# A four-layer decoder step on one core: the residual kept with features on partitions, and the layer norm done by matmul sums inside the next stage

### What does this kernel compute?

```
x = layer_norm(DN_ALPHA * x + h, ln_g[i, 0], ln_b[i, 0])      # h: the mixer's output
f = peer(x, w_q[i], keys_a[i], keys_b[i], u[i], v[i])
x = layer_norm(DN_ALPHA * x + f, ln_g[i, 1], ln_b[i, 1])

def layer_norm(x, g, b):                                       # over the 1024 features
    mu = x.mean(-1); var = square(x - mu).mean(-1)
    return (x - mu) * rsqrt(var + 1e-5) * g + b
```

### What does the change do?

The residual becomes `x_T`, features on partitions, and stays so. `residual_norm` and the two phases of transposes are gone. A new helper `norm` gives seven pieces, which are put into the blocks of the next stage: `project_in` of the next layer does the norm after the experts, `peer` the norm after the mixer, and a last phase does the final norm, transposes and stores. The mean and the mean square are matmuls with a 128 by 128 matrix of 1/1024 (`mean_w`), 8 f32 matmuls of 320 columns each, whose result stands on all partitions. `project_out` takes the weights as stationary operand and does a matmul of 256 and one of 64 columns for each of 24 pairs, as the v blocks do. Gains and offsets are loaded once and lie as columns in `ln_T`. The offset is added to `x_T` on POOL (L280 of the changed kernel); `x_hi` gets it as ACT's bias. The first three raw blocks are loaded in `project_out`; blocks 0 and 1 join those of POOL; the residual is written to DRAM in one DMA after the 16th query block.

The helper's pieces, DVE first, then ACT, PE and POOL:

```diff
+        def centre(dve, s):
+            for e in range(2):
+                f = slice(4 * e, 4 * e + 4)
+                nc.vector.scalar_tensor_tensor(out=x_T[:, f, 0:PROMPT], in0=x_T[:, f, 0:PROMPT],
+                                               scalar=ALPHA * y_scale,
+                                               in1=ps[:, 2 * e:2 * e + 2, :].rearrange("p a (b t) -> p (a b) t", b=2),
+                                               op0=ALU.mult, op1=ALU.add)
+                nc.vector.scalar_tensor_tensor(out=x_T[:, f, PROMPT:T], in0=x_T[:, f, PROMPT:T],
...
+                                               op0=ALU.mult, op1=ALU.add).then_inc(s.n_sum, 1)
+            dve.wait_ge(s.n_mean, 1)
+            for m in range(KT // 2):
+                two = x_T[:, 2 * m:2 * m + 2, :]
+                mean = ps[:, 5, 0:T].rearrange("p (o t) -> p o t", o=1).to_broadcast([128, 2, T])
+                nc.vector.tensor_tensor(two, two, mean, ALU.subtract).then_inc(s.n_cen, 1)
+
+        def scaled(dve, s, low=True):
+            dve.wait_ge(s.n_std, 1)
+            nc.vector.reciprocal(sd[:], sd[:]).then_inc(s.n_rs, 1)
+            dve.wait_ge(s.n_rs, 1)
+            for k in range(KT + 2):
+                if k < KT:
+                    nc.vector.scalar_tensor_tensor(out=x_T[:, k, :], in0=x_T[:, k, :], scalar=gain(k), in1=sd[:],
+                                                   op0=ALU.mult, op1=ALU.mult).then_inc(s.n_w, 1)
+                if k >= 2 and low:
+                    dve.wait_ge(s.n_hi, k - 1)
+                    nc.vector.scalar_tensor_tensor(out=x_lo[:, k - 2, :], in0=x_T[:, k - 2, :], scalar=shift(k - 2),
...
+        def squares(act, s):
+            for m in range(KT // 2):
+                act.wait_ge(s.n_cen, m + 1)
+                nc.scalar.activation(sq[:, 2 * m:2 * m + 2, :], x_T[:, 2 * m:2 * m + 2, :], ACT.Square
+                                     ).then_inc(s.n_sq, 1)
+
+        def deviation(act, s):
+            act.wait_ge(s.n_var, 1)
+            nc.scalar.activation(sd[:], ps[:, 6, 0:T], ACT.Sqrt, bias=y_eps[:, which:which + 1]).then_inc(s.n_std, 1)
+
+        def high(act, s, dst=x_hi):
+            for k in range(KT):
+                act.wait_ge(s.n_w, k + 1)
+                nc.scalar.activation(dst[:, k, :], x_T[:, k, :], ACT.Identity, bias=shift(k)).then_inc(s.n_hi, 1)
+
+        def sums(pe, s):
+            for k in range(KT):
+                if k % 4 == 0:
+                    pe.wait_ge(s.n_sum, k // 4 + 1)
+                last = nc.tensor.matmul(ps[:, 5, 0:T], mean_w[:], x_T[:, k, :], start=(k == 0), stop=(k == KT - 1))
+            last.then_inc(s.n_mean, 1)
+            for k in range(KT):
+                if k % 2 == 0:
+                    pe.wait_ge(s.n_sq, k // 2 + 1)
+                last = nc.tensor.matmul(ps[:, 6, 0:T], mean_w[:], sq[:, k, :], start=(k == 0), stop=(k == KT - 1))
+            last.then_inc(s.n_var, 1)
+
+        def offset(pool, s):
+            pool.wait_ge(s.n_lo, KT)
+            nc.gpsimd.tensor_tensor(x_T[:], x_T[:], ln_T[:, 1, layer, which, :].rearrange("p (k o) -> p k o", o=1)
+                                    .to_broadcast([128, KT, T]), ALU.add).then_inc(s.n_x, 1)
```

In `project_in`, POOL runs `offset` first and PE runs `sums`; PE, ACT and DVE then change so:

```diff
                             part_ready(g, f, k)
+                            if n == 0 and nm:
+                                pe.wait_ge(s.n_lo, k + 1)
...
-                split(0)
+                if nm:
+                    nm.squares(act, s)
+                    split(0, range(2))
+                    nm.deviation(act, s)
+                    nm.high(act, s)
+                    split(0, range(2, PARTS))
...
+                if nm:
+                    nm.centre(dve, s)
+                    low(0, range(2))
+                    nm.scaled(dve, s)
+                    low(0, range(2, PARTS))
```

In `project_out`, the loads of the first raw blocks and the matmuls of a block k:

```diff
+                for n in range(RING):
+                    sp.dma_start(raw[:, n], query_block(layer, n)).then_inc(s.ahead, 16)
...
-                    for i, (t0, r) in enumerate(TILES):
-                        for e, (ss, ww) in enumerate(((s_hi, w_hi), (s_hi, w_lo), (s_lo, w_hi))):
-                            for n in range(2):
-                                last = nc.tensor.matmul(ps[0:r, 2 * i + n, :], ss[:, k, t0:t0 + r],
...
+                    for f in range(KT):
+                        for m, (ww, ss) in enumerate(((w_hi, s_hi), (w_hi, s_lo), (w_lo, s_hi))):
+                            lhs = ww[:, k % 4, 128 * f:128 * f + 128]
+                            nc.tensor.matmul(ps[:, f // 2, 256 * (f % 2):256 * (f % 2) + 256], lhs, ss[:, k, 0:PROMPT],
...
+                            last = nc.tensor.matmul(ps[:, 4, SAMPLE * f:SAMPLE * f + SAMPLE], lhs, ss[:, k, PROMPT:T],
```

In `peer`, PE runs `sums` ahead of the blocks and DVE `centre` and `scaled`; the rest:

```diff
-            return 2 <= n < POOL_TO
+            return n < POOL_TO
...
+                    if n == 2 * PH:
+                        sp.wait_ge(s.n_x, 1)
+                        sp.dma_start(x_spill, x_T[:]).then_inc(s.spill, 16)
...
-                for n in range(RING):
-                    high(n)
+                high(0)
+                high(1)
+                nm.squares(act, s)
+                high(2)
+                nm.deviation(act, s)
+                nm.high(act, s)
...
+                    if n == RING:
+                        nm.offset(pool, s)
...
+                        if n == 0:
+                            pe.wait_ge(s.n_lo, k + 1)
```

More of the change, by code:

```diff
@@ L54 @@
 Side = namedtuple("Side", "signals load mask biases")
+Norm = namedtuple("Norm", "centre scaled squares deviation high sums offset")
+NORM_SIGNALS = ("n_sum", "n_mean", "n_cen", "n_sq", "n_var", "n_std", "n_rs", "n_w", "n_hi", "n_lo", "n_x")
 def ret_log_decay():
@@ L185, in build, with turned @@
-    with phase("loaded", "tp", "tp_used", "hi") as (block, s):
+    y_eps = sb("y_eps", [128, 2])
+    x_spill = nc.dram_tensor("x_spill", [128, KT, T], F32, kind="Internal").ap()
+    with ExitStack() as start_ctx, phase("loaded", "ln", "tp", "tp_used", "hi") as (block, s):
+        x_tok = sb("x_tok", [128, 3, D], ctx=start_ctx)
+        ln_rows = sb("ln_rows", [128, 128], ctx=start_ctx)
+        pieces = [(i, t0, r, q) for i, (t0, r) in enumerate(TILES) for q in range(KT // 4)]
+        def turned(n, r):
+            return ps[:, n % 2, :].rearrange("p (j t) -> p j t", j=4)[:, :, 0:r]
@@ L218, in project_in, with norm_of_experts @@
+    def norm_of_experts(layer, sq, sd):
+        return norm(layer, 1, V_SCALE * G_SCALE, sq, sd)
+    def project_in(w, jobs, layer, side=None):
         units = []
@@ L293, in _, with split @@
             def _(act):
-                def split(g):
+                def split(g, some=range(PARTS)):
                     j = jobs[g]
@@ L297, in split @@
                         act.wait_ge(s.out, units_through(g - 2))
-                    for m in range(PARTS):
+                    for m in some:
                         act.wait_ge(w_sem[g % 2][m], 16 * (g // 2 + 1))
@@ L529, in sgu @@
                          ACT.Gelu_apprx_tanh, b_row[:, D + GROUP * g:D + GROUP * g + GROUP]) for g in range(2)]
-            project_in(w_in, jobs, Side(("bias", "loaded", "zero", "spread"), load, mask, 32))
+            project_in(w_in, jobs, layer, Side(("bias", "loaded", "zero", "spread"), load, mask, 32))
             with phase("step", "var", "std", "gain", "ready", "mix", "mix_used", "stored") as (block, s):
@@ L784, in retention @@
                          for g in range(4)]
-                project_in(io["ret_w_in"][j], jobs)
+                project_in(io["ret_w_in"][j], jobs, layer)
                 att = sb("att", [128, H, 3, 128], ctx=ctx)
@@ L902, in retention @@
                           io["state_ret"][j], out[2][j], out[3][j])
-            project_out(io["ret_w_out"][j], g_T, 16)
+            project_out(io["ret_w_out"][j], g_T, 16, layer)
     def gla(j, layer):
@@ L1627, in build, with half_of, _ @@
             peer(layer)
-        with phase("stored") as (block, s):
+        with ExitStack() as ctx, phase(*NORM_SIGNALS, "tp", "out0", "out1", "stored") as (block, s):
+            sq = sb("sq", [128, KT, T], ctx=ctx)
+            sd = sb("sd", [128, T], ctx=ctx)
+            y_tok = sb("y_tok", [128, 3, D], ctx=ctx)
+            nm = norm_of_experts(DEPTH - 1, sq, sd)
+            def half_of(i, e):
+                r = ROWS[i]
+                return y_tok[0:r, i, 512 * e:512 * e + 512], ps[0:r, 2 * i + e, :]
+            @block.vector
+            def _(dve):
+                nm.centre(dve, s)
+                nm.scaled(dve, s, False)
+                for i in range(3):
+                    dve.wait_ge(s.tp, 4 + i)
+                    nc.vector.tensor_copy(*half_of(i, 1)).then_inc(s.out1, 1)
+            @block.scalar
+            def _(act):
+                nm.squares(act, s)
+                nm.deviation(act, s)
+                nm.high(act, s, x_T)
+                for i in range(3):
+                    act.wait_ge(s.tp, 1 + i)
+                    nc.scalar.copy(*half_of(i, 0)).then_inc(s.out0, 1)
```

(10 more changed lines are left out.)

277 lines of the change are left out of this document (97 added, 180 removed).

### What did one profiled run look like?

The page is one execution under the profiler, slowest core; times in us unless marked ns, Lnnn a source line. Parts: engine busy times, 40 slices in busy tenths (PEclk is TensorE's granted clock), DMA queues, the critical chain, the costliest instruction groups (busy, mean ns, idle before and its releaser), DMA issues. The chain is left out here.

```text
span 5263.2 us, 112304 instructions
## 1 busy us (share of the span) xinstructions
PE 4815.2 (91%) x48284; PEld 3633.4 (69%) x48284; DVE 3300.9 (63%) x6417; ACT 2184.5 (42%) x3029; POOL 661.5 (13%) x311
## 2 busy tenths in 40 slices
PE   7799999979588899999975879999998789999997
PEld 3477789975323677799954347778997457778996
DVE  3596778443544776787445259677854359577844
ACT  2475343434101673334433047534343257534343
POOL 0262000000100560000000026300000026200000
PEclk8899999989789999999987579999999789999998
DMA  2444444435153444444440244444443244444443
GB/s 87 129 160 157 149 149 146 159 124 186 46 182 131 147 160 155 149 146 151 160 151 8 62 122 157 160 145 153 145 158 133 78 133 158 157 148 150 145 161 121
DMA packets 289633, 725.93 MB, mean 138 GB/s; under 512 B 26003, under 2 KB 103396, under 8 KB 288116
## 3 DMA queue, kind: packets, MB, share of 16 engines
q1 hardware_dynamic: 289142, 718.74, 40.8%
HBM read 687.98 MB, written 30.67 MB: 137 GB/s over the span
## 5 line engine op out<-in xcount | busy, mean ns | idle before, releaser
L1498 DVE SCALAR_TENSOR_TENSOR b_lo<-raw,b_hi 128x1024 f16<-128x1024 f32 x808 | 989.6, 1225 | 902.4 <-ACT b_hi L1316 897.2
L1400 PE MATMUL ps<-x_hi,b_hi 128*128 128x320 f16 x4608 | 1273.3, 300 | 11.7 <-ACT b_hi L1316 11.4
L1316 ACT ACTIVATE b_hi<-raw 128x1024 f16<-128x1024 f32 x808 | 851.1, 1054 | 1034.5 <-PE ps L1421 1029.1
L1401 PE MATMUL ps<-x_lo,b_hi 128*128 128x320 f16 x4608 | 1273.2, 300 | 0.0
L1418 PE MATMUL ps<-w_hi,b_lo 128*128 128x256 f16 x4096 | 1119.3, 273 | 0.0
L1418 PE MATMUL ps<-w_lo,b_hi 128*128 128x256 f16 x4096 | 1119.1, 273 | 0.0
L1418 PE MATMUL ps<-w_hi,b_hi 128*128 128x256 f16 x4096 | 1118.7, 273 | 0.0
L1421 PE MATMUL ps<-w_hi,b_lo 128*128 128x64 f16 x4096 | 789.4, 193 | 0.0
L1421 PE MATMUL ps<-w_lo,b_hi 128*128 128x64 f16 x4096 | 789.4, 193 | 0.0
L1421 PE MATMUL ps<-w_hi,b_hi 128*128 128x64 f16 x4096 | 789.2, 193 | 0.0
L1404 PE MATMUL ps<-x_hi,b_lo 128*128 128x320 f16 x4608 | 721.4, 300 | 0.0
(11 more groups left out here) (222 smaller groups left out, 7074.3 us busy)
## 6 DMA issues: line engine op xcount, KB each, us to landing
raw<-in_peer_uT SPq DMA_DIRECT2D x512, 512.0 KB, 3.3
raw<-in_peer_v SPq DMA_DIRECT2D x512, 512.0 KB, 3.3
raw<-in_peer_w_q SPq DMA_DIRECT2D x64, 512.0 KB, 5.1
w_in<-in_ret_w_in SPq DMA_DIRECT2D x48, 512.0 KB, 5.3
w_in<-in_sgu_w_in SPq DMA_DIRECT2D x32, 512.0 KB, 7.9
s_in<-in_state_ret SPq DMA_DIRECT2D x32, 512.0 KB, 4.4
out<-s_new SPq DMA_DIRECT2D x32, 512.0 KB, 3.0
w_in<-in_gla_w_in SPq DMA_DIRECT2D x24, 512.0 KB, 7.1
```

Of the source, the lines that this page charges most:

```text
L1316: nc.scalar.activation(b_hi[:, p], raw[:, p], ACT.Copy, scale=scale_of(n)).then_inc(s.hi, 1)
L1400: nc.tensor.matmul(dst, b_hi[:, p, k, :], x_hi[:, k, :], start=(k == 0), stop=False)
L1401: nc.tensor.matmul(dst, b_hi[:, p, k, :], x_lo[:, k, :], start=False, stop=False)
L1498: nc.vector.scalar_tensor_tensor(out=b_lo[:, p].rearrange("p k e -> p (k e)"), in0=raw[:, p].rearrange("p k e -> p (k e)"), scalar=scale_o ...
```

### What were the times without the change?

| what | value |
|---|---|
| median of 3 runs | 5263.16 us (5262.91 to 5264.59) |
| the profiled execution's own time | 5264.96 us |
| its span, first to last instruction | 5263.2 us |
| PE busy | 4815.2 us, 91% of the span |
| DVE, ACT, POOL busy | 63%, 42%, 13% |
| mean granted TensorE clock | 0.932 of 2.4 GHz |
| share of the 16 DMA engines | 40.8% |

### What was expected?

PE was taken as the bound, busy 91% of the span, with gains only at stage borders and in project_out. 31.6 + 6 + 20.7 + 9.3 - 1.6 = 66 us less gave 5197 us, range 5168 to 5230.

### Did it help?

Change in run time: -1.6%.

The changed kernel took **5176.27 us** (median of 4 runs, 5174.31 to 5177.76), the kernel before 5263.03 (5261.48 to 5264.59). The ratio is 0.9835 with a 95% interval from 0.9818 to 0.9852: 86.8 us less. The forecast was 5197, 66 less, with a range from 5168 to 5230.

What follows compares the result with a forecast made beforehand.

Steps and rivals of the forecast that it cites:

- rival 1: After the experts: POOL's offset does not hold the weights' low parts; 17.6 us more gained, 5180 us; chance 0.14.
- project_out, 31.6: project_out: 40 blocks, each 3.32 us apart in place of 4.11, 31.6 us less in all.
- After a mixer, 1.5 each: Four borders from the norm's first operation to query block 0's copy: 1.5 us less each, 6 us in all.
- The reciprocal: Norm's reciprocal of 320 elements on DVE: taken as 2.4 us, from 2.1 to 2.8, lower bound 0.55.
- After the experts, 6.9 each: Three borders up to project_in's 24th matmul, DVE's L419 held by POOL's offset: 6.9 us less each, 20.7 in all.
- the second weight group: Layer 3's project_in: SP's load waits for POOL's memset behind the offset; costed at nothing, up to 3 us without cover.
- The end, 9.3: Final norm, transposes and stores, once: 30.2 us in place of 39.5, 9.3 us less.
- The start, -1.6: Kernel start: ACT copies each transposed piece twice, 1.6 us more.
- Rival 2: Norm borders: the f32 sums run at half clock throughout; only 18.6 us less, 5245 us; chance 0.14.
- the forecast's one stretch of 1.7: Norm's mean on PE: one half-clock stretch after PE's idle time adds 1.7 us.
- Rival 3: Norm sums at eight borders: each f32 matmul of 320 columns costs 1.36 us; 18 us slower, 5281; chance 0.04.
- The rule that was weighed: DVE's first sums beside POOL's blocks 0 and 1: by the rule no cost, by the trace row up to 6 us.

Runs made afterwards that it cites:

- run 1: Changed kernel with POOL's offset in project_in put behind the mask and the first weight group's low parts: 5163.20 us.
- Run 5: Changed kernel with project_out put back to the old form, 18 matmuls of 512 columns a block in place of 48: 5195.70 us.
- Run 6: Changed kernel with the reciprocal of 320 elements done three times in a row: 5214.20 us.
- run 2: Changed kernel with the first weight group after the experts split ahead of the norm's work, POOL's offset left in place: 5158.08 us.
- run 3: Changed kernel with six matmuls into an unread bank ahead of the mean's sums at each border: 5170.65 us.
- run 7: Changed kernel with POOL's offset last, six matmuls ahead of the mean's sums, and the first weight group split in the norm's gaps: 5149.84 us.
- run 4: Changed kernel with 34 matmuls into an unread bank between the second sum and the first block at each border: 5177.46 us.
- run 10: run 7 plus filling matmuls behind the second sum, in block 0 and unit 0 (fewer towards their ends), and 20 ahead of each project_out: 5133.53 us.

### Why was the prediction right, point by point?

- **Direction and bound.** Right: the gain lies at the borders and in project_out, and the stretch between borders did not move. 66 of 86.8 us were foreseen. The 21 missing ones are two terms that were sized too small, the borders after the mixers (9.0 us by the ledger) and those after the experts (12.1); project_out and the end came out near, and the start went 1.2 the other way. The measured 5176 lies 4 us from rival 1's 5180 and 21 from the forecast. Had there been no run 1, the time alone would have spoken for the wrong mechanism: the three borders do wait for POOL's offset, and the surplus comes from elsewhere.
- **project_out, 31.6.** Measured 32.6. Run 5 shows what the period of 4.11 contained: about 0.2 a block was the change to the tile of 64 and back.
- **After a mixer, 1.5 each.** Measured 3.9, 2.5, 4.1 and 4.5. In layer 0 the steps were: mean T+7.8 (measured 7.9), root done T+14.6 (14.7), reciprocal 2.4 (2.15), the 16 operations 8.0 (7.5, ended at T+24.4 in place of 25.1), then from there to the end 3.9 (2.24). The 3.9 are 2.7 for the last pair and the low matmuls, 0.4 up to the copy that the working does not list, and 0.8 of half clock. That last step is the mis-sized one, 1.7 of the 2.4 us in layer 0; I had added a half-clock remainder on top of matmuls that I had already priced at half clock, and the granted clock rose within them (PEclk 0.50 from 198 to 199 and 0.80 from 199 to 200).
- **The reciprocal.** The earlier trace rows held its price: from four and eight elements 6.25 ns an element, so 203 + 312 x 6.25 = 2153 ns for 320. It took 2152. The row of one element, which made me go up to 2.4, was not on that line. Run 6 shows that it is on the path at all eight borders. The estimate worked out from the Trainium skill ("VectorE: DVE Perf Modes", section "First, the fixed hardware budget": the divide step is repeated eight times for each element) was 2.7; the trace does not agree, it shows 19% less.
- **After the experts, 6.9 each.** Measured 9.7, 11.4 and 11.7. The mechanism, DVE's third low part held by POOL's offset, is right, and run 1 shows it: rival 1 falls. The size of the offset, 5.85 from the earlier trace rows by proportion, was 4.46; the start of it was T+25.2, not T+26.4; and 24th matmuls ended at T+33.9, 32.5 and 34.0 in place of 37.1, 10.8 us in all; this is most of the surplus. A smaller part is on the side of before: I took layer 0's 44.0 for all three, and to the end of the 24th matmul the distance was 44.1, 44.5 and 46.0, 2.7 us in all. In layer 3 the second weight group came late as weighed (its first low part at T+38.1, in place of T+31.8 and T+30.1 at the other two borders), and PE had no wait there, so this cost nothing.
- **The end, 9.3.** Measured 9.5. **The start, -1.6.** Measured -1.75 at the first project_in matmul and -2.8 at project_out. With the same code up to there, the profiles of runs 1, 2, 3, 5 and 6 reached project_out of layer 0 at 143.4, 143.8, 142.8, 142.8 and 143.3 us, so of the 2.8 some 0.8 to 1.8 belong to the one execution that I read.
- **The clock.** Rival 2 (half clock through both sums) is refuted: L270 and L275 took 6.26 and 4.58 us, as the forecast's one stretch of 1.7 has it. Rival 3 would have needed 1.36 us a matmul; 8 took 4.58, 0.57 each.
- **POOL's blocks 0 and 1** ran from 175.99 to 180.20. DVE's second L223 took 1.21 us beside them, but it had begun before POOL, at 175.27. The row that tells is the L227 behind it, which began inside POOL's first block:

```profile
176.40 0.41 DVE L227 SCALAR_TENSOR_TENSOR x_T<-x_T,ps 128x256 f32<-128x256 f32 x1
```

The first L227 took 0.41 us too, at 174.94 without POOL. So an operation with one operand in PSUM was not held though it came second, while L419, with both in SBUF, was held until POOL's end. The rule that was weighed, that a DVE instruction with at most one SBUF input does not contend (the Trainium skill, "SBUF — State Buffer", section "Who interferes with whom"), stands: the trace agrees, 0.41 us beside POOL and 0.41 without it.

### What carries over to other kernels?

When a border between stages is a chain over four engines, put nothing on an engine's queue ahead of the chain's own steps that nobody in the chain waits for: here moving a bulk operation behind the last part that PE needs was worth 13 us, and doing those parts in the chain's gaps some 8 more (run 7 less runs 1 and 3; in the profiles the 24th matmul ended 2.4 to 3.4 us ahead of run 1's T+28.3 at each of three borders). Work on weights that land only at T+4.2 does not belong ahead of a step of the chain on the same engine (run 2). Price half clock where work is intermittent and not only where PE is idle, and when you fill PE's gaps, fill them through to the first block that is dense: the middle gap alone gave nothing (run 4), and 20 matmuls that ended 2.21 us early gave nothing in layer 1 (run 10). For the reciprocal the slope between the two widest rows gave the price of a much wider one, and the narrowest row led away from it.
